# Expert layer: the query's norm applied behind its product, expert numbers found by eights, the last four rows and the residual summed by TensorE

## The edit

Four edits, all in the last stage. (1) TensorE turns the residual itself; ScalarE copies two of the four strips and VectorE two; 1/rms is spread over the partitions by a small matmul in the midst of the query's product, and scales the query where it is copied out of PSUM. (2) The best sums are found, and their numbers looked up, eight at a time, and GpSimd waits for eight. (3) The last four `v` rows are no longer added by VectorE: TensorE multiplies them by `fold` scaled with their weights. (4) The residual enters the same accumulation through an identity matrix, VectorE and ScalarE copy a half of the output each, and each half is stored from its own queue.

```diff
+PE_LAST = 4
...
-            for half in range(2):
-                sp.wait_ge(fin_ok, 2 * half + 2)
-                sp.dma_start(out[:, half * 512:(half + 1) * 512], x_rep[0:OWN, half * 512:(half + 1) * 512]).then_inc(out_sem, 16)
+            sp.wait_ge(fin_ok, 2)
+            sp.dma_start(out[:, 0:512], x_rep[0:OWN, 0:512]).then_inc(out_sem, 16)
...
-            pe.wait_ge(xsn_ok, 1)
             for c in range(KC):
-                last = nc.tensor.transpose(ps[:, 6, c * OWN:(c + 1) * OWN], xsn[0:OWN, c * P:(c + 1) * P], ident[0:OWN, 0:OWN])
+                if c == 0:
+                    pe.wait_ge(res_ok, 1)
+                if c == KC // 2:
+                    pe.wait_ge(own_in, 1)
+                last = nc.tensor.transpose(ps[:, 6, c * OWN:(c + 1) * OWN], x_own[0:OWN, c * P:(c + 1) * P], ident[0:OWN, 0:OWN])
             last.then_inc(yt_done, 1)
             pe.wait_ge(y2_ok, 3)
...
+                if k == 5:
+                    pe.wait_ge(xsn_ok, 1)
+                    nc.tensor.matmul(ps[:, 2, 0:1], con("spread")[0:OWN, :], colw[0:OWN, PRSTD:PRSTD + 1], start=True, stop=True).then_inc(pq_done, 1)
             last.then_inc(pq_done, 1)
...
-            pe.wait_ge(used, 4 * PK)
             pe.wait_ge(r_ok, 10)
-            for a in range(2):
+            for s in range(HPC):
+                nc.tensor.matmul(strip(3, s, QUARTER), ident[0:OWN, 0:OWN], x_own[0:OWN, quarter(s)], start=True, stop=False,
+                                 tile_position=(0, s * OWN))
+
+            def fold(a):
+
                 for s in range(HPC):
-                    last = nc.tensor.matmul(strip(3, s, QUARTER), con("fold"), accv[:, a, quarter(s)], start=(a == 0), stop=(a == 1),
-                                            tile_position=(0, s * OWN))
+                    nc.tensor.matmul(strip(3, s, QUARTER), con("fold"), accv[:, a, quarter(s)], start=False, stop=False, tile_position=(0, s * OWN))
+
+            foldv = v3(qhT, OWN)
+            pe.wait_ge(fin_ok, 1)
+            for i in range(PE_LAST):
+                n = 4 * PK - PE_LAST + i
+                pe.wait_ge(rows_in[n % GRING], 16 * (n // GRING + 1))
+                for s in range(HPC):
+                    last = nc.tensor.matmul(strip(3, s, QUARTER), foldv[:, i, :], gathered[:, n % GRING, quarter(s)], start=False,
+                                            stop=(i == PE_LAST - 1), tile_position=(0, s * OWN))
+                if i == PE_LAST - 2:
+                    pe.wait_ge(used, 4 * PK - PE_LAST)
+                    fold(0)
+                    fold(1)
             last.then_inc(fold_done, 1)
...
+            rows_wait(act, "mix_o")
+            for s in range(2, HPC):
+                last = nc.scalar.activation(x_own[0:OWN, quarter(s)], strip(5, s, QUARTER), ACT.Copy)
+            last.then_inc(own_in, 1)
+            act.wait_ge(own_in, 1)
...
+            act.wait_ge(fold_done, 1)
+            for s in range(2, HPC):
+                last = nc.scalar.activation(x_rep[0:OWN, quarter(s)], strip(3, s, QUARTER), ACT.Copy)
+            last.then_inc(own_in, 1)
+            act.wait_ge(own_in, 2)
+            act.dma_start(out[:, 512:1024], x_rep[0:OWN, 512:1024]).then_inc(out_sem, 16)
...
-                if n < 2 * PK and n % PK == 0:
-                    pool.wait_ge(ids_ok, n // PK + 1)
+                if n < 2 * PK and n % 8 == 0:
+                    pool.wait_ge(ids_ok, n // 8 + 1)
...
             rows_wait(dve, "mix_o")
-            for s in range(HPC):
+            for s in range(2):
                 last = nc.vector.tensor_copy(x_own[0:OWN, quarter(s)], strip(5, s, QUARTER))
             last.then_inc(res_ok, 1)
+            dve.wait_ge(yt_done, 3)
+            nc.vector.tensor_tensor(v3(x_pT, OWN), v3(ps[:, 6, 0:KC * OWN], OWN), bcast(par("g_ffn2").unsqueeze(2), KC, OWN),
+                                    ALU.mult).then_inc(y2_ok, 1)
 
 
 
             dve.wait_ge(sq_done, 4)
             nc.vector.tensor_scalar(colw[0:OWN, PVAR:PVAR + 1], colw[0:OWN, PSS:PSS + 1], 1.0 / D, EPS, ALU.mult, ALU.add).then_inc(var_done, 1)
             dve.wait_ge(sd_done, 4)
-            dlink(dve, nc.vector.reciprocal(colw[0:OWN, PRSTD:PRSTD + 1], colw[0:OWN, PSD:PSD + 1]))
-            nc.vector.tensor_scalar(xsn[0:OWN, :], x_own[0:OWN, :], colw[0:OWN, PRSTD:PRSTD + 1], None, ALU.mult).then_inc(xsn_ok, 1)
-            dve.wait_ge(yt_done, 3)
-            nc.vector.tensor_tensor(v3(x_pT, OWN), v3(ps[:, 6, 0:KC * OWN], OWN), bcast(par("g_ffn2").unsqueeze(2), KC, OWN),
-                                    ALU.mult).then_inc(y2_ok, 1)
+            nc.vector.reciprocal(colw[0:OWN, PRSTD:PRSTD + 1], colw[0:OWN, PSD:PSD + 1]).then_inc(xsn_ok, 1)
+            dve.wait_ge(xsn_ok, 1)
             dve.wait_ge(late_in, 48)
+            dve.wait_ge(own_in, 1)
...
             dve.wait_ge(pq_done, 1)
-            nc.vector.tensor_copy(prow, ps[:, 0, :]).then_inc(qrow_ok, 1)
+            dlink(dve, nc.vector.tensor_copy(col(PSCALE), ps[:, 2, 0:1]))
+            dve.wait_ge(pq_done, 2)
+            nc.vector.tensor_scalar(prow, ps[:, 0, :], col(PSCALE), None, ALU.mult).then_inc(qrow_ok, 1)
...
-                top16((l,), candv, v3(cand2, PK * PK), topv, topu)
...
-                for a in range(2):
-                    dlink(dve, nc.vector.tensor_tensor(eqv[:, a], bcast(slotv[:, a, l, :].unsqueeze(2), PK, PK),
-                                                       bcast(con("iota").unsqueeze(1), PK, PK), ALU.is_equal))
-                    dlink(dve, nc.vector.tensor_tensor(eqv[:, a], eqv[:, a], bcast(kfv[:, 2 * l + a, :].unsqueeze(1), PK, PK), ALU.mult))
-                    dlink(dve, nc.vector.tensor_reduce(ixv[:, a, l, :], eqv[:, a], AX.X, ALU.add))
-                nc.vector.scalar_tensor_tensor(ids[:, PK * l:PK * (l + 1)], ixv[:, 0, l, :], float(NKEY), ixv[:, 1, l, :], ALU.mult,
-                                               ALU.add).then_inc(ids_ok, 1)
...
+                for part, a in enumerate((candv, cand2v)):
+                    eight = slice(8 * part, 8 * part + 8)
+                    g = 2 * l + part
+                    dlink(dve, nc.vector.max(topv[:, l, eight], a[:, l, :]))
+                    dlink(dve, nc.vector.max_index(topu[:, l, eight], topv[:, l, eight], a[:, l, :]))
+                    nc.vector.tensor_scalar(place[:, g % 2, 0:8], topu[:, l, eight], 4, None, ALU.logical_shift_right)
+                    dlink(dve, nc.vector.tensor_scalar(place[:, g % 2, 8:PK], topu[:, l, eight], PK - 1, None, ALU.bitwise_and))
+                    dlink(dve, nc.vector.tensor_copy(placev[:, g, :], place[:, g % 2, :]))
+                    both = eqv[:, 0:2, 0:8, :]
+                    dlink(dve, nc.vector.tensor_tensor(both, bcast(placev[:, g, :].rearrange("p (a k) -> p a k", a=2).unsqueeze(3), 2, 8, PK),
+                                                       bcast(con("iota").unsqueeze(1).unsqueeze(1), 2, 8, PK), ALU.is_equal))
+                    dlink(dve, nc.vector.tensor_tensor(both, both, bcast(kfv[:, 2 * l:2 * l + 2, :].unsqueeze(2), 2, 8, PK), ALU.mult))
+                    dlink(dve, nc.vector.tensor_reduce(ixv[:, 2 * g:2 * g + 2, :], both, AX.X, ALU.add))
+                    nc.vector.scalar_tensor_tensor(ids[:, 8 * g:8 * g + 8], ixv[:, 2 * g, :], float(NKEY), ixv[:, 2 * g + 1, :], ALU.mult,
+                                                   ALU.add).then_inc(ids_ok, 1)
+                    if part == 0:
+                        dlink(dve, nc.vector.match_replace(cand2v[:, l, :], topv[:, l, eight], a[:, l, :], -3.0e38))
...
+            foldv = v3(qhT, OWN)
+            for i in range(PE_LAST):
+                e = 2 * PK - PE_LAST + i
+                last = nc.vector.tensor_scalar(foldv[:, i, :], con("fold"), wexp[:, e:e + 1], None, ALU.mult)
+            last.then_inc(fin_ok, 1)
+            for e in range(2 * PK - PE_LAST):
...
-            for s in range(HPC):
-                nc.vector.tensor_tensor(x_rep[0:OWN, quarter(s)], strip(3, s, QUARTER), x_own[0:OWN, quarter(s)], ALU.add).then_inc(fin_ok, 1)
+            for s in range(2):
+                last = nc.vector.tensor_copy(x_rep[0:OWN, quarter(s)], strip(3, s, QUARTER))
+            last.then_inc(fin_ok, 1)
```

More of the change, by code:

```diff
@@ L664, in build @@
         res_ok, xsn_ok = sem("res_ok"), sem("xsn_ok")
-        sc_done, sc_ok, gsub_ok, gexp_ok, ids_ok, used, gelu_ok, fold_done, fin_ok, out_sem = (sem(n) for n in (
-            "sc_done", "sc_ok", "gsub_ok", "gexp_ok", "ids_ok", "used", "gelu_ok", "fold_done", "fin_ok", "out_sem"))
+        sc_done, sc_ok, gsub_ok, gates_ok, ids_ok, used, own_in, fold_done, fin_ok, out_sem = (sem(n) for n in (
+            "sc_done", "sc_ok", "gsub_ok", "gates_ok", "ids_ok", "used", "own_in", "fold_done", "fin_ok", "out_sem"))
         rows_in = [sem(f"rows_in{s}") for s in range(GRING)]
@@ L675, in build @@
         NEGM, MT, CT, EM, DEN, RDEN, SS, VAR, SD, RSTD, NMAX, FDEN, FRDEN = 0, 1, 2, 4, 5, 6, 7, 8, 9, 10, 12, 14, 16
+        PSCALE = 31
```

(29 more changed lines are left out.)

## What the kernel has to compute

```python
h_res = h_res + concat([y_m, y_f]) @ w_out
...
xb = _rmsnorm(h_res, norm_ffn)          # x * rsqrt(mean(x*x) + EPS) * g
qh = (xb @ w_query).reshape(tb, PEER_HEADS, 2, PEER_HALF)
scores = einsum('thpc,hpnc->thpn', qh, keys32)
val, idx = top_k(scores, PEER_TOPK)     # 16 of 128, twice per head
cand = val[:, :, 0, :, None] + val[:, :, 1, None, :]
cand_id = idx[:, :, 0, :, None] * N_KEYS + idx[:, :, 1, None, :]
top_s, pos = top_k(cand, PEER_TOPK)     # 16 of 256
ids = take_along_axis(cand_id, pos)
gate = softmax(top_s)
act = gelu(einsum('ted,td->te', u_emb[ids], xb))
out = h_res + einsum('te,ted->td', gate * act, v_emb[ids])
```

## Where the time went without the edit

| what | value |
|---|---|
| time, median of 3 runs | 967.58 us (964.58 to 970.33) |
| time of the profiled execution | 964.21 us |
| its span (slowest core; all cores 955.8 to 962.3) | 962.3 us |
| busy: PE / DVE / ACT / POOL | 798.1 / 697.7 / 481.3 / 108.3 us |
| DMA share of the last seven slices of 24 us | tenths 6 1 7 9 9 9 4 |
| moved in 845 to 890 and 890 to 925 us | 300 and 323 GB/s, DMA share 0.94 and 1.00 |
| moved in 816 to 822 and 822 to 832 us | 352 and 2 GB/s |
| moved in 952 to 954 and 954 to 956 us | 39 and 8 GB/s |
| one gather, from issue to landing, median | 13.0 us |
| GpSimd, 64 gather issues in 844.7 to 940.8 us | 76.8 us busy, 0.3 us between two |
| VectorE waits for `peer_u` rows / for `peer_v` rows | 10.3 / 11.3 us |
| MAX8, index and lookup passes over 128x256 on DVE | 0.42 to 0.43 us each |
| L1331, 16 matmuls of 128x256 on four strips | 1.9 us busy |

### Its profile

The page is one execution under the profiler, slowest core; times in us unless marked ns, Lnnn a source line. Parts: engine busy times, 40 slices in busy tenths (PEclk is TensorE's granted clock), DMA queues, the critical chain, the costliest instruction groups (busy, mean ns, idle before and its releaser), DMA issues.

```text
span 962.3 us, 16055 instructions; the slowest of 8 cores (955.8 to 962.3 us)
## 1 busy us (share of the span) xinstructions
PE 798.1 (83%) x6466; PEld 710.8 (74%) x6466; DVE 697.7 (73%) x1200; ACT 481.3 (50%) x818; POOL 108.3 (11%) x113
## 2 busy tenths in 40 slices
PE   4999999999999998999999999999989978500000
PEld 3877699999999998768899999999987644200000
DVE  3695468887788889955448878888867761487687
ACT  4565457665555767975647655555645250100000
POOL 0000000000000016200000000000000010078770
PEclk9999999999999999998999999999999976855555
DMA  8562255556565564252056556555563396179994
GB/s 268 183 195 89 78 172 169 193 179 196 179 192 180 174 193 137 89 167 74 1 153 214 192 181 192 182 194 179 178 217 111 108 293 222 61 230 332 318 338 183
DMA packets 48313, 172.84 MB, mean 180 GB/s; under 512 B 5520, under 2 KB 6928, under 8 KB 47984
## 3 DMA queue, kind: packets, MB, share of 16 engines
q1 hardware_dynamic: 36672, 129.93, 41.4%
q0 software_dynamic: 10800, 39.33, 12.3%
q10 hardware_dynamic: 768, 2.57, 1.1%
HBM read 170.62 MB, written 0.13 MB: 177 GB/s over the span
## 4 chain that ended last, share of the span: by engine, by line
PE 72%; DVE 11%; POOL 8%; issue 4%; DMA 3%; ACT 2%; POOLq 0%; DVEq 0%; SPq 0%; ACTq 0%
PE ps L568 10%; PE ps L570 10%; PE ps L569 10%; POOL arena L1806 8%; PE ps L598 6%; PE ps L596 6%; PE ps L597 6%; PE ps L615 4%; PE ps L806 2%; DMA arena<-peer_v,ids 2%; DMA ring<-stream 2%; DVE ring_lo L553 1%; PE ps L1054 1%; PE ps L1305 1%; PE ps L954 1%
## 5 line engine op out<-in xcount | busy, mean ns | idle before, releaser
L568 PE MATMUL ps<-ffn_x_hi,ffn_hi 128*128 128x256 f32 x672 | 188.6, 281 | 0.0
L570 PE MATMUL ps<-ffn_x_hi,ring_lo 128*128 128x256 f32 x672 | 188.3, 280 | 0.0
L569 PE MATMUL ps<-ffn_x_lo,ffn_hi 128*128 128x256 f32 x672 | 187.2, 279 | 0.0
L553 DVE TENSOR_TENSOR ring_lo<-ring,ffn_hi 128x1024 fp32r<-128x1024 f32 x132 | 160.2, 1217 | 3.3 <-ACT ffn_hi L546 3.1
L546 ACT ACTIVATE ffn_hi<-ring 128x1024 fp32r<-128x1024 f32 x132 | 138.9, 1055 | 35.9 <-PE ps L598 29.9
L568 PEld LDWEIGHTS ps<-ffn_x_hi,ffn_hi 128*128 128x128 f32 x672 | 126.0, 188 | 0.1
L569 PEld LDWEIGHTS ps<-ffn_x_lo,ffn_hi 128*128 128x128 f32 x672 | 126.0, 187 | 0.0
L570 PEld LDWEIGHTS ps<-ffn_x_hi,ring_lo 128*128 128x128 f32 x672 | 125.8, 187 | 0.0
L1331 PE MATMUL ps<-xT,cst 128*32 128x256 f32 x16 | 1.9, 634 | 120.0 <-DVE xT L2550 120.0
L598 PE MATMUL ps<-hT_hi,ring_lo 128*128 128x256 f32 x352 | 98.9, 281 | 0.0
L597 PE MATMUL ps<-hT_lo,ffn_hi 128*128 128x256 f32 x352 | 98.6, 280 | 0.0
(11 more groups left out here) (568 smaller groups left out, 2010.9 us busy)
## 6 DMA issues: line engine op xcount, KB each, us to landing
ring<-stream SPq DMA_DIRECT2D x241, 512.0 KB, 3.4
arena<-stream POOLq DMA_DIRECT2D x8, 512.0 KB, 10.2
prm<-params SPq DMA_DIRECT2D x1, 1060.0 KB, 14.9
xT<-x_in ACTq DMA_DIRECT2D x2, 512.0 KB, 9.0
arena<-keys ACTq DMA_DIRECT2D x1, 1024.0 KB, 8.9
early<-stream POOLq DMA_DIRECT2D x2, 512.0 KB, 15.4
cst<-consts SPq DMA_DIRECT2D x1, 969.0 KB, 17.9
arena<-arena SPq DMA_DIRECT2D x4, 128.0 KB, 2.4
```

What stands on the lines that cost most here:

```text
L553: nc.vector.tensor_tensor(ring_lo[:, n % RING, :], ring[:, n % RING, :], W_HI[name][tile % HI].bitcast(F32), ALU.subtract).then_inc(lo_ok, 1)
L568: nc.tensor.matmul(ps[:, bank, 0:width], w_hi[:, c, :], x_hi[:, c, :], start=(c == 0), stop=False)
L569: nc.tensor.matmul(ps[:, bank, 0:width], w_hi[:, c, :], x_lo[:, c, :], start=False, stop=False)
L570: last = nc.tensor.matmul(ps[:, bank, 0:width], w_lo[:, c, :], x_hi[:, c, :], start=False, stop=(c == KC - 1))
```

## Measured

The edit saved 0.79% of the run time.

| what | before | after |
|---|---|---|
| median (runs) | 967.58 us (7) | 959.73 us (7) |
| profiled execution, slowest core's span | 962.3 us | 955.7 us |
| ratio after / before | | 0.9921, 95% interval 0.9902 to 0.9939 |

The account below looks back on a forecast made before the run. The prediction saw a serial chain, a stretch bound by gathers on nearly full DMA engines, then a tail. Its terms, 3.0 + 2.7 + 2.7 + 0.9 = 9.3 us, gave 958.3 us; it predicted 958.5 us, range 954.5 to 963.0.

Parts of the forecast that it names:

- The norm leaves the chain and the copies are shared: Residual to query: Square and scaling leave the chain (2.5 us), shared copies save 0.85 us; 3.0 us counted in all.
- the five streamed weight tiles: Query's product: the last tile lands near 821.5 us, and five tiles in line should just keep ahead of TensorE.
- The clock in the query's product: Query's product: rival from the experiments, not the prediction, that the clock made it longer; no chance given.
- Eight numbers instead of sixteen: Search and lookup before the first gather: one search and three lookup passes, 3.1 us instead of 5.8, gaining 2.7 us.
- The transfer only moves: Gathers: bytes stay and their engines are full, so the whole transfer should only move forward.
- The way to 967 us that was feared: Gathers: slower pace as extra VectorE passes delay dot products, eating early gains; about 967 us; within 0.5% given 0.11.
- The last rows: Tail: VectorE finishes before the last landing, four TensorE matmuls (0.6 us) follow instead of 1.3 plus 2.0; 2.7 us.
- The output in two shared halves: Output at the end: two passes instead of four of 1.77 us, gaining 0.9 us.

## Looking back

### Why the prediction was right in the sum, and where its steps missed

The kernel took 0.9921 of the time before, 7.6 us less; 9.1 us were forecast (958.5 us, against 959.7 us measured). The main cause: a block of gathers whose length did not change (107.1 us from first to last packet as a mean of the 8 cores, before and after) was started earlier, and what stands behind it was done sooner. Up to the first gather the cores needed 4.7 us less, behind the last packet 2.5 us less. Undone one at a time, waiting for sixteen numbers again costs 4.0 us, the last four rows by VectorE again 2.7 us, and the norm ahead of the product again 2.5 us; only the first of the three has an interval clear of the change's, and for the other two the stage that was touched moved by 1.46 and 2.0 us.

- **The norm leaves the chain and the copies are shared: right that it starts the product earlier, too large in what that is worth, forecast 3.0 us, won 2.06 us.** From the output projection's end to the product's start 3.62 us were won, near the 3.4 us counted. The step that failed is that the five streamed weight tiles, the last landing near 821.5 us, would just keep ahead of TensorE. On that core of the kernel before the last one landed at 822.6 us, and as a mean of the cores it lands 6.86 us behind the projection's end before and 7.19 us after. Before, the product began 5.78 us behind the projection, two to five of the five tiles had landed by then, and one core of eight waited for tiles, 0.97 us. Started at 2.16 us it found one tile, on all eight cores, and weight loading waited 3.7 to 5.5 us in all for the others. The product grew from 9.33 to 10.89 us, and on every core it ends 5.84 to 5.94 us behind the last tile's landing (6.07 to 10.02 us before): beyond that an earlier start wins nothing. With the streamed tiles taken last the product took 8.48 us and the kernel 956.17 us, 2.4 us less by the ratio, though the intervals overlap; with the norm ahead again, so that the product starts late, it took 9.21 us.
- **The clock in the query's product: not what makes TensorE wait.** In the changed kernel six cores kept a granted clock of 1.00 (2.4 GHz) through the product, and all eight waited, also the one that began it at 0.50; and at 0.50 TensorE needs 0.86 us for a tile, while the tiles landed 1.2 to 2.4 us apart. On the slowest core the clock fell around the first long wait, from 1.00 (821 to 822 us) to 0.50 (823 to 824 us), and the first matmuls behind it took 1.07 us, where 0.60 us is the duration at full clock; by the distance of its product's end from the last landing, 5.94 us where the other seven have 5.84 or 5.85, this cost it 0.1 us. The kernel before began its product at 0.50 on every core, behind a pause of TensorE. The Trainium skill, "TensorE: Matmul & The Clock Gate", section "What's actually happening", lists an idle or cold TensorE at 1.2 GHz; by that table, the trace agrees, with 0.50 granted in the stretch from 821 to 826 us of the kernel before.
- **Eight numbers instead of sixteen: right.** Forecast 2.7 us, measured 2.67 us from the product's end to the first gather issue. With only GpSimd's wait set back to sixteen this stage took 14.48 instead of 10.94 us, and the kernel 0.9962 instead of 0.9921 of the time before.
- **The transfer only moves: right.** 107.11 us before, 107.14 after, 107.87 when it started 3.5 us later, all as means of the 8 cores; between runs that mean varied by up to 2.1 us. The way to 967 us that was feared, by a slower pace or late dot products, did not come.
- **The last rows: right in mechanism, too large in size.** Forecast 2.7 us, measured 1.82 us from the last packet to the end of TensorE's sum (4.06 to 2.24), and 1.5 us (3.71 to 2.22) without the one core whose VectorE was late before. The step that was mis-sized: four matmuls of 0.6 us right behind the last landing. The fold of the two accumulators (eight matmuls, 16 records of the trace) is put between the third of TensorE's rows and the last; at half clock it takes 1.7 us, while the transfer is already at 0 GB/s, and the last row waits. With the fold behind the first row instead, seven cores showed 1.58 us as a mean and the eighth 4.29, since VectorE was late there; the time was 960.53 us, no gain. That the gain counts from the landing and not by VectorE's passes was right: with all rows back on VectorE this stage grew from 2.24 to 3.70 us, by 1.46 us and not by four passes, 5.1 us.
- **The output in two shared halves: right, 0.91 us for 0.9 forecast,** but 0.28 us were given back between the last pass and the end. Both stores are now issued at the same time, 953.30 and 953.38 us in the slowest core. Why the end then takes longer was not tried.

The terms summed to 9.3 us, and the stages saved 6.93 us. Of the 2.4 us between them, 0.9 each are the norm's and the last rows', and 0.5 us were lost in two stages that had no term: from the first issue to the first packet, and from VectorE's last pass to the end. That the timed gain, 7.6 us, lies nearer to the forecast than the stages do is within its interval of 5.9 to 9.5 us and no merit of the forecast.

### What to carry to other kernels

Around a transfer of fixed length, count the serial stages up to its first issue and behind its last landing: what the stages saved here, 6.9 us, came through within the measurement (7.6 us), and 3.5 us put back into the wait for the first numbers cost 4.0 us in the time. When a stage is started earlier, set the landing of each of its inputs against the new start, not the old one: the stage cannot end before the last landing and what has to follow it, here 5.85 us. Taking the late inputs last shortens what has to follow, and here it cost nothing. Place what can be done early between the landings so that nothing stands between the last landing and its use, but only if what it needs is surely there: with the fold moved ahead, one core of eight stood 2.63 us in it.

### What the runs showed of the hardware that I had not expected

The same 64 records of the query's product took 9.33 us when all eight cores began it at a granted clock of 0.50, and 8.48 us when seven of eight began it at once at 1.00, with the streamed tiles taken last, though a matmul more was in it and four cores still waited for a tile; the one core that neither waited nor left 1.00 took 7.52 us. So the pause ahead of the product cost more than its own length. The gathers' block did not shrink when it was started 3.5 us later, but its mean over 8 cores still varied between 107.1 and 109.2 us from run to run, and single cores between 103.8 and 111.3 us, more than most of the stages that were changed.
